# Reordered steps in the retention stage and at the start of the gated stage of a two-block sequence model

### What is the reference?

```python
def retention(q, k, v, gn_gain):
    ...
    scores = jnp.einsum('bncht,bnmht->bhncm', qc, kc) * intra_decay[:, None]
    intra = jnp.einsum('bhncm,bnmhe->bnche', scores, vc)
    ...
    cross = jnp.einsum('bncht,hc,nbhte->bnche', qc, xi, states_before)
    out = intra + cross
    mu = jnp.mean(out, axis=-1, keepdims=True)
    var = jnp.mean(jnp.square(out - mu), axis=-1, keepdims=True)
    out = (out - mu) * lax.rsqrt(var + LN_EPS) * gn_gain.astype(f32).reshape(RET_HEADS, RET_DV)
    return out.reshape(bsz, seq_len, RET_WIDTH)

def hybrid_mixer(...):
    ...
    y_s5 = rms_norm(s5_mixer(...), s5_gain)
    y_ret = retention(q, k, v, gn_gain) * jax.nn.silu(gate)
    y = jnp.concatenate([y_s5, y_ret], axis=-1).astype(x.dtype)
    return y @ w_out

def chunked_gated_linear_attention(q, k, v, log_g):
    ...
        cum = jnp.cumsum(gi, axis=-2)
        diff = cum[..., :, None, :] - cum[..., None, :, :]
        decay = jnp.where(causal, jnp.exp(jnp.where(causal, diff, 0.0)), 0.0)
        scores = jnp.einsum('bhid,bhjd,bhijd->bhij', qi, ki, decay)
        o = jnp.einsum('bhij,bhje->bhie', scores, vi)
        o = o + jnp.einsum('bhid,bhde->bhie', qi * jnp.exp(cum), state)
    ...
```

### What does the change do?

Four pieces of order are changed, and no operation is added or removed. On TensorE the outputs of the last retention tile, `outs(7)`, are issued at the head of iteration 9, ahead of `project(2)`, and no longer behind it. On ScalarE the gate copies 2, 3 and 4 stand behind `normed` of their iteration, no longer ahead of it. On VectorE the low parts `turned` of iterations 4 to 6 stand behind `norm`. In the gated stage the first job's second-level exponentials and the exponentials of the cumulated gates (`begin_rest`) are done directly in `begin`, ahead of the value copies, and no longer inside them.

```diff
--- before.py
+++ after.py
@@ -711,13 +711,13 @@
                     6: ((gate, 4), (squares, 0), (gate, 5)),
                     7: ((root, 0), (gate, 6), (gate, 7)),
                     8: ((project, 0), (project, 1), (turn_out, 4)),
-                    9: ((project, 2), (outs, 7), (turn_out, 5), (project, 3)),
+                    9: ((project, 2), (turn_out, 5), (project, 3)),
                     10: ((project, 4), (turn_out, 6), (project, 5)),
                     11: ((turn_out, 7), (project, 6))}
             for n in range(12):
                 if 1 <= n < 9:
                     scores(n - 1)
-                if 2 <= n < 9:
+                if 2 <= n < 10:
                     outs(n - 2)
                 if n < 8:
                     u = claim(e, ("flip", n), at=2)
@@ -1306,11 +1306,10 @@
                     1: ((value, 6), (value, 7)),
                     2: ((sigmoid, 0), (sigmoid, 1)),
                     3: ((gate, 0), (gate, 1)),
-                    4: ((sigmoid, 2),),
-                    5: ((sigmoid, 3),),
-                    6: ((gate, 5),),
+                    4: ((gate, 2), (sigmoid, 2)),
+                    5: ((gate, 3), (sigmoid, 3)),
+                    6: ((gate, 4), (gate, 5)),
                     7: ((cuts, 1), (y_high, 0), (cuts, 2), (cuts, 3), (gate, 6), (gate, 7), (y_high, 1))}
-            first = {4: (gate, 2), 5: (gate, 3), 6: (gate, 4)}
             for n in range(12):
                 if n < 8:
                     u = lots["flip", n]
@@ -1320,9 +1319,6 @@
                     act_evac(e, u, KQT[:, n % 2, :, :].rearrange("p a c -> p (a c)"))
                 if 4 <= n < 8:
                     turned(n - 4)
-                if n in first:
-                    what, i = first[n]
-                    what(i)
                 if 3 <= n < 11:
                     normed(n - 3)
                 if n >= 8:
@@ -1612,10 +1608,7 @@
                     begin(0)
                 for a in range(nh):
                     dst = VA[:, :, 128 * a:128 * a + 128] if nh == 2 else VB[:, :, :]
-                    for x, _ in enumerate(act_values_steps(e, ("cv", j, a), dst, [])):
-                        if j == 0 and a == 0 and x == 7:
-                            begin_rest(0)
-                        yield
+                    yield from act_values_steps(e, ("cv", j, a), dst, [])
 
             def gates(j):
                 nh = gated_job(j)[0]
@@ -1642,14 +1635,12 @@
                 e.activation(KXT[:, i % 2, :], PS[:, u.b, 0:128], ACT.Copy).then_inc(u.drained, 1)
 
             def begin(j):
+                CU, base = INP[j % 2][2], 128 * (j % 2)
                 level_exp(j, 0)
                 if j:
                     e.wait_ge(c_o, 8 * j)
                 e.wait_ge(c_dx, j + 1)
                 e.activation(KX[:, :], DDs[0][:, :], ACT.Exp, scale=-1.0).then_inc(c_a, 1)
-
-            def begin_rest(j):
-                CU, base = INP[j % 2][2], 128 * (j % 2)
                 level_exp(j, 1)
                 e.wait_ge(c_cum, j + 1)
                 e.activation(sm[:, base:base + 8], CU[:, 127:1024:128], ACT.Exp).then_inc(act, ca.up())
@@ -1659,7 +1650,6 @@
                 nh, base = gated_job(j)[0], 128 * (j % 2)
                 if j:
                     begin(j)
-                    begin_rest(j)
                 fill.tick(per[0])
                 for n in range(8):
                     if n + 2 < 7:
@@ -2051,10 +2041,12 @@
                     if i < 4:
                         e.wait_ge(g_ylo2, i + 1)
                     dve_block(e, "x1", 0, i, RX, x1_landed)
-                if 4 <= n < 8:
-                    turned(n - 4)
+                if n == 7:
+                    turned(3)
                 if 3 <= n < 11:
                     norm(n - 3)
+                if 4 <= n < 7:
+                    turned(n - 4)
                 if n == 1:
                     for p in range(4):
                         e.wait_ge(g_hi, p + 1)
```

### Where does the old version spend its time?

The page is one execution under the profiler, slowest core; times in us unless marked ns, Lnnn a source line. Parts: engine busy times, 40 slices in busy tenths (PEclk is TensorE's granted clock), DMA queues, the critical chain, the costliest instruction groups (busy, mean ns, idle before and its releaser), DMA issues.

```text
span 3139.6 us, 35710 instructions
## 1 busy us (share of the span) xinstructions
PE 3041.6 (97%) x14710; PEld 2499.1 (80%) x14710; DVE 1245.6 (40%) x2353; ACT 913.7 (29%) x1340; POOL 1047.0 (33%) x514
## 2 busy tenths in 40 slices
PE   8999999999999999999999999999999999999998
PEld 7777788888888877777777777788888788888886
DVE  8837642112221155454536644532545111121115
ACT  3223342121211233333424543432333212111111
POOL 4443354322323252111322333232223733333335
PEclk9899999999999999999999999999999999999999
DMA  6332311111111112111110111124330111111111
GB/s 210 85 110 69 101 47 48 53 62 47 47 47 54 47 63 88 48 55 61 41 44 31 54 47 54 41 68 157 138 134 28 59 49 68 47 47 47 54 41 54
DMA packets 70897, 207.62 MB, mean 66 GB/s; under 512 B 11376, under 2 KB 19968, under 8 KB 70720
## 3 DMA queue, kind: packets, MB, share of 16 engines
q1 hardware_dynamic: 70736, 205.34, 20.4%
HBM read 172.54 MB, written 32.77 MB: 65 GB/s over the span
## 4 chain that ended last, share of the span: by engine, by line
PE 85%; POOL 4%; ACT 3%; DVE 3%; issue 3%; DMA 1%; SPq 0%; ACTq 0%; DVEq 0%; POOLq 0%
PE PS L436 48%; PE PS L476 7%; PE PS L478 7%; PE PS L477 7%; PE PS L756 3%; PE PS L1067 3%; POOL WL L2538 2%; PE PS L944 1%; PE PS L974 1%; PE PS L502 1%; PE PS L563 1%; PE PS L858 1%; PE PS L859 1%; PE PS L857 1%; PE PS L957 1%
## 5 line engine op out<-in xcount | busy, mean ns | idle before, releaser
L2538 POOL TENSOR_TENSOR WL<-WR,WH 128x1024 fp32r<-128x1024 f32 x241 | 580.5, 2416 | 1853.9 <-ACT WH L1167 1853.8
L436 PE MATMUL PS<-XH,WH 128*128 128x512 f32 x2176 | 690.8, 399 | 16.9 <-DVE XL L1788 9.2
L436 PE MATMUL PS<-XL,WH 128*128 128x512 f32 x2176 | 674.4, 391 | 0.0
L436 PE MATMUL PS<-XH,WL 128*128 128x512 f32 x2176 | 672.2, 390 | 0.0
L436 PEld LDWEIGHTS PS<-XH,WH 128*128 128x128 f32 x2176 | 397.1, 189 | 108.4 <-issue 25.4
L436 PEld LDWEIGHTS PS<-XL,WH 128*128 128x128 f32 x2176 | 410.1, 188 | 87.4
L436 PEld LDWEIGHTS PS<-XH,WL 128*128 128x128 f32 x2176 | 409.6, 188 | 87.7
L1167 ACT ACTIVATE WH<-WR 128x1024 fp32r<-128x1024 f32 x241 | 253.2, 1055 | 666.8 <-PE PS L478 443.3
L476 PE MATMUL PS<-WH,HH 128*128 128x512 f32 x736 | 286.4, 389 | 2.5 <-POOL HL L2570 2.5
L477 PE MATMUL PS<-WL,HH 128*128 128x512 f32 x736 | 286.3, 389 | 0.0
L478 PE MATMUL PS<-WH,HL 128*128 128x512 f32 x736 | 286.3, 389 | 0.0
(11 more groups left out here) (349 smaller groups left out, 3986.0 us busy)
## 6 DMA issues: line engine op xcount, KB each, us to landing
WR<-in_weights SPq DMA_DIRECT2D x241, 512.0 KB, 3.6
gates<-EG SPq DMA_DIRECT2D x18, 512.0 KB, 5.2
EI<-gates SPq DMA_DIRECT2D x18, 512.0 KB, 4.7
BR<-brbuf SPq DMA_DIRECT2D x12, 512.0 KB, 6.3
RAWX<-in_xT SPq DMA_DIRECT2D x8, 512.0 KB, 7.6
spill<-STQ SPq DMA_DIRECT2D x16, 256.0 KB, 2.3
RX<-in_x SPq DMA_DIRECT2D x8, 512.0 KB, 6.5
xbuf<-XF SPq DMA_DIRECT2D x8, 512.0 KB, 2.6
```

The costliest lines, as they stand in the source:

```text
L436: last = e.matmul(PS[:, u.b + h, :], w, x[:, k, 512 * h:512 * h + 512], start=k == 0 and w is w1 and x is xh, stop=k == nk - 1 and w is w2)
L2538: e.tensor_tensor(WL[:, v % NSPL, :], WR[:, v % NRAW, :], WH[:, v % NSPL, :].bitcast(F), ALU.subtract).then_inc(w_lo, 1)
```

### What were the times without the change?

| | |
|---|---|
| time, median of 3 runs | 3144.12 us (3141.87 to 3144.75) |
| the profiled execution's own time | 3141.87 us |
| its span | 3139.6 us |
| TensorE (PE) busy | 3041.6 us, 97% of the span |
| VectorE (DVE), ScalarE (ACT), GpSimd (POOL) busy | 40%, 29%, 33% |
| TensorE in the chain that ended last | 85% of the span |
| mean granted TensorE clock | 0.991 of full speed |
| granted clock in 272 to 280 us and in 360 to 366 us | 0.79 and 0.72 |

### What happened to the run time?

Change in run time: +0.51%.

| | before | after |
|---|---|---|
| time, median of 4 runs | 3144.43 us (3141.87 to 3145.34) | 3163.53 us (3159.53 to 3168.46) |
| ratio after / before, 95% interval | | 1.0051 (1.0026 to 1.0077) |
| the profiled execution's own time, its span | 3141.87, 3139.6 us | 3164.47, 3162.3 us |
| TensorE busy, idle in the span | 3041.6, 98.0 us | 3049.1, 113.2 us |
| mean granted TensorE clock | 0.991 | 0.987 |

A forecast was written before the change was run, and what follows sets the result against it. TensorE, busy for 97% of the span, was taken to set the time. Its stalls, 3.2 + 0.5 - 0.9 + 2.2 + 3.6 = 8.6 us, about 11 us with clock falls, gave 3154.5 us, from 3147 to 3161.

The forecast's parts named there:

- Gate copy behind the normalisation, iteration 4: Retention, iteration 4: ScalarE's evacuation ends near 259.3, TensorE loses about 3.2 us more; same order in iteration 5, about 0.5 us.
- Low parts behind the statistics: Retention, VectorE: statistics come 2.0 us earlier, saving about 0.9 us of TensorE's waits at iteration 7.
- The last tile's outputs: Retention, iteration 9: TensorE stalls about 4.4 us for tile 5's bank, the 2.20 us wait disappears; about 2.2 us lost.
- The exponentials ahead of the value copy: First gated job: ScalarE's second-level exponentials precede the copy TensorE waits for; transposes begin 3.6 us later.
- The clock: Behind 2 us stalls: granted clock falls, about 1.7 us each; two or so more bring 8.6 us to about 11.
- The other side: Whole chain: earlier statistics pull VectorE and ScalarE forward, later waits absorb new stalls, ending at 3141 us; chance of faster 0.06.

### Why the direction was right and the sum too small

The main cause of the loss is a matter of order: the change puts the release of something that TensorE needs next behind longer work of the releasing engine, or TensorE's taking of it ahead of its release. TensorE, which is busy for 97% of the span, waits four times for over 4 us: 4.66, 4.46 and 4.16 us in retention, 4.62 us in the first gated job. Net of the waits that went, those found in these two places add 13.7 us of idle time. Behind the waits its clock falls, and in the whole span TensorE is busy 7.5 us longer with the same instructions, not all of it behind these waits; 15.2 us of idle and 7.5 us of busy time make the 22.7 us by which the profiled span grew. With the gate copies and low parts moved together and nothing else, the kernel took 3157.32 us against 3144.90 (ratio 1.0041, interval 1.0026 to 1.0056), so by the medians these two orders carry most of the loss. The last tile's outputs alone (1.0007, 0.9994 to 1.0019) and the gated job's exponentials alone (1.0009, 0.9998 to 1.0019) each put their wait of over 4 us into the trace, but their cost to the whole time is too small to be told from none.

The forecast was 3154.5 us, from 3147 to 3161, and slower with a chance of 0.78. It came out slower. About 10 us of loss were forecast; the medians of four runs lie 19.1 us apart, with 3163.53 us 2.5 us above the range, and the ratio over more runs, 1.0051, makes about 16 us, with the median of 17 runs, 3159.59 us, inside the range. The waits were forecast to add 8.6 us and added 13.7; without the wait of 4.46 us that the forecast left out they come to 9.3 us.

- **Gate copy behind the normalisation, iteration 4: right, a little small.** TensorE's next block takes the bank that ScalarE's copy frees. The forecast was 3.2 us more of waiting, from statistics that come 2.0 us earlier. The normalisation began only 1.1 us earlier (258.11 for 259.24), and the wait grew by 3.87 us, from 0.79 to 4.66. The low part of VectorE was a release here too, of the other bank that this block takes: with the low parts alone moved TensorE waited 3.12 us, and in the whole change the still later gate copy hides that. In iteration 5, 0.5 us was forecast, and the wait grew from 2.07 to 2.70.
- **Low parts behind the statistics: the step that failed.** VectorE's subtractions that read a transposed tile out of PSUM were put behind its statistics. It was counted as a gain alone, statistics that come earlier, 0.9 us saved. That wait of 0.87 us, at the scores of iteration 7, did go, but TensorE now came there later by what it waited just ahead, so the saving by earlier statistics is not shown. The low part is also the release of bank 7, a term that the sum left out: the gate block of iteration 6 takes that bank, and TensorE waited 4.46 us there, where it had waited for nothing. With the low parts alone moved, the same block waited 4.47 us. The trace of before held the warning: the low part of tile 2 ran from 291.28 us for 1.13 us and the block began at 292.46, with next to no slack, while the statistics put ahead of it take over 4 us.
- **The last tile's outputs: right.** TensorE now comes to the bank before ScalarE has drained the tile that stands in it. 4.4 us of wait for ScalarE's drain were forecast, and 4.16 us measured; the 2.20 us wait at the last transpose went in return.
- **The exponentials ahead of the value copy: right.** TensorE transposes what ScalarE copies, and ScalarE now does the exponentials first. 3.6 us were forecast; the wait grew from 1.18 to 4.62 us, 3.44 us.
- **The clock: right in kind, too small.** Two or so more falls of 1.7 us were added, which brought the sum of 8.6 to about 11 us, though two make 3.4 and the sum 12.0. In retention the clock fell four times where it had fallen twice, and TensorE's busy time up to the work behind retention grew by 4.1 us; over the whole span it grew by 7.5 us. A wait does not always bring a fall: with the low parts alone moved the clock stayed at 1.00 behind a wait of 3.12 us and fell behind one of 2.07 us, to 0.79 in 272 to 280 us. With matmuls that nobody reads put into four of retention's waits, the clock stayed at 1.00 and retention's successor started 7.8 us earlier. The Trainium skill, on its page "TensorE: Matmul & The Clock Gate", Part 1, has it that a monitor of TensorE's activity switches the array between 1.2 and 2.4 GHz, and that the number of slow matmuls differs between runs of one kernel. The trace agrees on the levels, with 0.43 and 0.23 us between the starts of 512-column matmuls.
- **The other side** was that the earlier statistics pull the chain forward and later waits swallow the new ones. With each part alone no such return is seen: the start of the work behind retention moved by 9.6 us with the gate copies, 4.7 us with the low parts and 3.1 us with the outputs.

What stays open is where the clock falls away from these places. In 1500 to 1520 us, which the change does not touch, it was 0.83 in the changed kernel and 1.00 before, an estimated 3.4 us (0.17 of 20 us). The same fall stands at the same work in four of the eight profiles, those of the whole change, of the low parts alone, of the last tile's outputs alone and of gate copies and low parts together, while TensorE is busy without a gap, at eight matmuls whose operands stand on 16 of the 128 partitions. With the low parts alone moved 5 us of the 9.8 us by which the span grew came behind retention. No experiment isolates those falls. Chance also moves the start of the work behind retention: with the exponentials alone moved, where retention's code is as before, it came 1.7 us earlier (419.43 for 421.08).

### What carries over to other kernels?

Before an instruction is moved back in its engine's order, ask what its completion releases, not only who reads its result: the evacuation of a bank was here the last thing between the busiest engine and its next block, and the trace shows the slack as the time between that release and the block's start. Where two late releases free banks of the same block, their costs did not add here (5.93 us with the gate copy late, 3.12 us with the low part late, 4.65 us with both), so price the later of the two as it then comes. And price a wait of TensorE with the time at the lower clock behind it: in retention here about 10 us more of waiting came with about 4 us more of busy time for the same matmuls.

### What did the runs show of the hardware?

One kernel, run many times, is not one time here. The changed kernel ran from 3149.16 to 3168.51 us, with a mean granted clock of 0.991 at the lower and 0.986 at the upper end. On spans of 3147.3 and 3166.3 us the shares below full clock are 28 and 44 us, so by this estimate about 16 of the 19 us between them go with the clock.

VectorE's smallest operations were slow beside GpSimd. In the statistics of iteration 4 of the changed kernel 128x4 tensor operations took 0.57 to 0.65 us while GpSimd ran 0.72 us tensor operations back to back, and 0.16 us in iteration 6 once GpSimd had stopped. This fits that statistics begun 1.8 us earlier (250.48 for 252.25) ended only 1.1 us earlier; no run separates it. The Trainium skill, page "SBUF — State Buffer", section "SBUF: two separate sides", says that a VectorE operation with two inputs in SBUF and a GpSimd operation that reads SBUF exclude each other for a whole instruction; the trace agrees in so far as the slow ones last nearly as long as one of GpSimd's 0.72 us. Operations with one input were slow as well: three 128x4 tensor-scalar operations took 1.65 us beside GpSimd and 0.58 us in iteration 5, without it.
